# An expert ring of eight slots, row stores moved from GpSimd's queue to ScalarE's, and two norms summed in another order

**Trace summary.** How to read it: one execution, slowest core, us unless ns; L and a number is a source line. 1 busy time by engine, 2 the same in 40 slices (tenths; PEclk the granted TensorE clock), 3 DMA queues, 4 the chain that set the end, 5 groups by cost and what they waited for, 6 DMA issues and landing times.

```text
span 1807.8 us, 30729 instructions
## 1 busy us (share of the span) xinstructions
PE 1620.8 (90%) x12539; PEld 1196.8 (66%) x12539; DVE 466.2 (26%) x1212; ACT 305.4 (17%) x601; POOL 192.0 (11%) x289
## 2 busy tenths in 40 slices
PE   5999999999889989898877999999899888989876
PEld 4868768687568767565655666557777666656664
DVE  3224142241433001000116445551150000000015
ACT  3110110101140111110115222220130111111113
POOL 0100000000002111110120230000003111111120
PEclk9999999999889999999987999998989999998996
DMA  9957384573740977889963330107214768888942
GB/s 355 360 186 263 113 291 138 199 250 119 270 155 7 332 291 271 316 301 388 384 221 106 95 96 1 30 1 276 97 48 151 289 219 307 312 300 326 375 157 89
DMA packets 209333, 383.40 MB, mean 212 GB/s; under 512 B 30799, under 2 KB 77829, under 8 KB 209102
## 3 DMA queue, kind: packets, MB, share of 16 engines
q1 hardware_dynamic: 161300, 325.36, 49.7%
q0 software_dynamic: 35232, 39.76, 6.9%
q10 hardware_dynamic: 12698, 16.75, 2.7%
HBM read 348.83 MB, written 32.77 MB: 211 GB/s over the span
## 4 chain that ended last, share of the span: by engine, by line
PE 51%; DMA 34%; DVE 5%; issue 5%; POOL 2%; ACT 1%; POOLq 1%; SPq 0%; DVEq 0%; ACTq 0%
PE PS L411 47%; DMA y_rows<-arena 32%; POOL arena L1931 1%; PE PS L666 1%; DVE xT L1712 1%; DMA arena<-y_rows,didx 1%; PE PS L455 1%; PE PS L1010 1%; DVE wring L1785 1%; DMA arena<-x_sample 1%; DVE rs L1425 0%; POOL idxc L1927 0%; DVE arena L1693 0%; DVE arena L1871 0%; DMA arena<-h_rows,idxc 0%
## 5 line engine op out<-in xcount | busy, mean ns | idle before, releaser
L411 PE MATMUL PS<-wring,arena 128*64 128x128 f32 (+4 forms) x7136 | 552.5, 317 | 20.8 <-ACT arena L1203 17.1
L411 PEld LDWEIGHTS PS<-wring,arena 128*64 128x64 f32 (+2 forms) x7136 | 390.0, 137 | 165.7 <-issue 129.6
L411 PE MATMUL PS<-hT,wring 128*128 128x260 f32 (+2 forms) x1696 | 371.8, 385 | 10.4 <-ACT hT L1123 9.9
L411 PEld LDWEIGHTS PS<-hT,wring 128*128 128x128 f32 (+1 forms) x1696 | 315.2, 191 | 64.0 <-issue 14.3
L1078 ACT ACTIVATE arena<-PS 128x512 f32<-128x512 f32 (+4 forms) x132 | 86.6, 659 | 754.9 <-PE PS L411 285.3
L1670 DVE TENSOR_TENSOR arena<-arena,PS 128x128 f32<-128x128 f32 x92 | 26.5, 288 | 377.6 <-PE PS L411 271.2
L411 PE MATMUL PS<-arena,wring 128*128 128x260 f32 (+1 forms) x448 | 98.3, 400 | 7.5 <-issue 7.1
L411 PE MATMUL PS<-arena 128*128 128x128 f32 (+5 forms) x512 | 102.2, 400 | 2.2 <-DVE arena L1503 1.3
L411 PEld LDWEIGHTS PS<-arena,wring 128*128 128x128 f32 (+1 forms) x448 | 79.5, 190 | 25.0 <-issue 12.0
L411 PEld LDWEIGHTS PS<-arena 128*128 128x128 f32 (+1 forms) x512 | 70.7, 201 | 36.3 <-issue 21.7
L733 PE MATMUL PS<-shape_tables_sb,arena 128*128 128x128 f32 x192 | 34.7, 308 | 56.7 <-DMA arena<-h_rows,idxc 54.5
(11 more groups left out here) (270 smaller groups left out, 1371.0 us busy)
## 6 DMA issues: line engine op xcount, KB each, us to landing
wring<-moe_w_gate SPq DMA_DIRECT2D x32, 2048.0 KB, 13.6
wring<-moe_w_up SPq DMA_DIRECT2D x32, 2048.0 KB, 18.4
wring<-moe_w_down SPq DMA_DIRECT2D x32, 2048.0 KB, 18.7
wring<-w_ada SPq DMA_DIRECT2D x24, 2048.0 KB, 14.1
wring<-ret_w_in SPq DMA_DIRECT2D x16, 1024.0 KB, 8.7
y_rows<-arena POOLq DMA_DIRECT2D x62, 256.0 KB, 12.3
wring<-state_ret SPq DMA_DIRECT2D x8, 1024.0 KB, 7.9
out_state_s<-wring ACTq DMA_DIRECT2D x8, 1024.0 KB, 10.5
```

What stands on the lines that cost most here:

```text
L411: return pe.matmul(out, lhsT=lhsT, rhs=rhs, start=start, stop=stop)
```

**Old kernel.**

- time, median of 3 runs: 1804.04 us (1795.92 to 1807.42)
- profiled execution: its time / its span: 1809.3 us / 1807.8 us
- TensorE busy / mean granted clock: 1620.8 us (90%) / 0.938
- VectorE, ScalarE, GpSimd busy: 466.2, 305.4, 192.0 us
- DMA, mean over the span: 212 GB/s (383.40 MB)

**Reference program.**

```python
def rmsnorm(x, g):
    y = x * lax.rsqrt(jnp.mean(x * x, axis=-1, keepdims=True) + EPS)
    return y * g
...
    x = x + g1[:, None, :] * y                                   # mixer's residual
    h = modulate(rmsnorm(x, P['norm_ffn_g'][l]), sh2, sc2)       # the norm ahead of the experts
    x = x + g2[:, None, :] * moe_ffn(h, ...)
...
def moe_ffn(...):
    ...                                                          # gates: 2 of 16 experts per token
    hid = jax.nn.silu(jnp.einsum('td,edf->tef', t, w_gate)) * jnp.einsum('td,edf->tef', t, w_up)
    hid = hid * gates.astype(hid.dtype)[..., None]
    routed = jnp.einsum('tef,efd->td', hid, w_down)
    shared = (jax.nn.silu(t @ ws_gate) * (t @ ws_up)) @ ws_down
    return routed + shared
```

**Change tried.** Three things. GpSimd only gathers: ScalarE issues the store of a unit right behind its copy from PSUM, and waits for the previous store itself; gathered rows, transposed rows and output rows get three separate regions of the arena. The ring of expert weights has eight places in place of six: the six slots, a region of the arena (`spare`), and tables that are done with by then (`dead`, in two parts). In the norms ahead of the experts (k = 1 and 4) ScalarE squares each tile of `xT` when its residual is done, GpSimd adds seven of the eight squares, and TensorE sums that one and the eighth; the square root is taken in two halves, and the sample tokens are normalised after the first half of the prompt tokens.

```diff
+        rows, hbt, yout = (arena[:, i * 512:(i + 1) * 512] for i in range(3))
+        spare = arena[:, 3 * 512:3 * 512 + 4096]
...
+        RING = 8
+
+        def place_of(l, k):
+            n = k % RING
+            if n in (4, 5):
+                return "spare" if n == 5 else "dead"
+            return (L[l]["base"] + (n if n < 4 else n - 2)) % 6
+
+        def parts_of(l, k):
+            at = place_of(l, k)
+            if at == "dead":
+                return ((dead[:, 0:3072], 0), (apart.rearrange("p a b -> p (a b)")[:, 0:1024], 3072))
+            return ((spare if at == "spare" else W[:, at, :], 0),)
...
             def norm_sum(k):
                 g = claim(("ss", k), "act")
+                if k in (1, 4):
+                    seven, eighth = (squares_at(k)[:, t, :, :] for t in (0, DT - 1))
+                    pe.wait_ge(seven_summed, k // 3 + 1)
+                    for a in range(2):
+                        mm(g[:, a, 0:HALF], ones, seven[:, a, :], True, False)
+                    pe.wait_ge(sq_ready, (k - (k > 3)) * DT + DT)
+                    for a in range(2):
+                        last = mm(g[:, a, 0:HALF], ones, eighth[:, a, :], False, True)
...
# ScalarE, norm
-                    act.wait_ge(x_updated, x_need)
+                    sq_at = squares_at(k) if k in (1, 4) else hT
                     for t in range(DT):
-                        act.activation(hT[:, t, :, :], xT[:, t, :, :], ACT.Square,
+                        act.wait_ge(x_updated, x_need - DT + t + 1 if k in (1, 4) else x_need)
+                        act.activation(sq_at[:, t, :, :], xT[:, t, :, :], ACT.Square,
                                        scale=D ** -0.5).then_inc(sq_ready, 1)
...
# ScalarE, one unit
                     copy_rows(b + 2)
                     act.wait_ge(s["y_done"], b + 1)
                     if not first:
-                        act.wait_ge(s["y_free"], b)
-                    cp(ysb[0][:, 0:512], psY).then_inc(s["yout_ready"], 1)
+                        act.wait_ge(s["stored"], b * 16)
+                    cp(yout, psY).then_inc(s["yout_ready"], 1)
+                    act.wait_ge(s["yout_ready"], b + 2)
+                    y_rows = y_dram.rearrange("(b t) (h c) -> b h t c", t=UNIT, h=2)
+                    dst = y_rows[b] if isinstance(b, int) else y_rows[bass.ds(b, 1)].rearrange("a h t c -> (a h) t c")
+                    act.dma_start(dst, yout).then_inc(s["stored"], 16)
...
# GpSimd
+            def sum_squares(k):
+                sq_at = squares_at(k)
+                flat4 = lambda t: sq_at[:, t, :, :].rearrange("p a b -> p (a b)")
+                for t in range(1, DT - 1):
+                    pool.wait_ge(sq_ready, (k - (k > 3)) * DT + t + 1)
+                    last = pool.tensor_tensor(flat4(0), flat4(0), flat4(t), ALU.add)
...
                 gather(0)
                 pool.wait_ge(s["th_done"], 1)
                 gather(1)
-                pool.wait_ge(s["th_done"], 2)
-                gather(2)
-                store(0)
                 last = pool.value_load(units[0:1, NE:NE + 1], min_val=NE - 1, max_val=MAXUNIT - 1)
-                with pool.Fori(1, last) as b:
-                    pool.wait_ge(s["stored"], b * 16)
-                    pool.sem_inc(s["y_free"], 1)
+                with pool.Fori(0, last) as b:
                     pool.wait_ge(s["th_done"], b + 2)
                     gather(b + 2)
-                    store(b)
...
# SyncE, expert weights
-                for k in range(6):
-                    if k == 4:
-                        sp.wait_ge(group_done, last_group[load_no[("wsu", l)]])
-                        sp.dma_start(hT..., A["shared_w_down"][l]...).then_inc(s["wsd_in"], 16)
+                for k in range(4):
                     free_slot(s["prior"] + k)
                     fetch(k)
+                sp.wait_ge(s["sc_filled"], 1)
+                fetch(4)
+                sp.wait_ge(s["rows_out"][0], 48)
+                sp.wait_ge(s["rows_out"][1], 32)
+                fetch(5)
+                sp.wait_ge(group_done, last_group[load_no[("wsu", l)]])
+                sp.dma_start(hT..., A["shared_w_down"][l]...).then_inc(s["wsd_in"], 16)
+                for k in (6, 7):
+                    free_slot(s["prior"] + k - 2)
+                    fetch(k)
                 sp.wait_ge(s["route_ready"], 1)
-                for e in range(2, NE):
-                    hi = sp.value_load(units[0:1, e - 2:e - 1], min_val=e - 1, max_val=MAXUNIT)
-                    sp.wait_ge(s["gate_done"], hi * 2)
-                    fetch(3 * e)
...
+                for k in range(RING, 3 * NE):
+                    e, j = (k - RING) // 3, (k - RING) % 3
+                    if j == 0:
+                        hi = sp.value_load(units[0:1, e:e + 1], min_val=e + 1, max_val=MAXUNIT)
+                    sp.wait_ge(s[("gate_done", "up_done", "y_done")[j]], hi if j == 2 else hi * 2)
+                    fetch(k)
```

More of the change, by code:

```diff
@@ L202, in build @@
         ysb = [c2(D) for _ in range(2)]
+        rows, hbt, yout = (arena[:, i * 512:(i + 1) * 512] for i in range(3))
+        hbt = hbt.rearrange("p (j n) -> p j n", j=4)
+        spare = arena[:, 3 * 512:3 * 512 + 4096]
         sg = c2(FE)
@@ L278, in build @@
         slot_in = [sem(f"slot_in{i}") for i in range(6)]
+        side_in = {n: sem(f"{n}_in") for n in ("dead", "spare")}
         group_done = sem("group_done")
@@ L285, in build @@
             sem(n) for n in ("squares_ready", "h_scaled", "h_ready", "h_sample_ready"))
+        seven_summed, rms_ready = sem("seven_squares_summed"), sem("rms_ready")
         q_ready, k_ready, ks_ready, st_updated, o_ready, oc_ready, osq_ready, y_ready = (
@@ L292, in build @@
         outs_done = sem("latents_out")
+        row_in = [sem(f"expert_rows_in{i}") for i in range(10)]
         L = []
@@ L296, in build @@
                      "th_done gate_done up_done y_done ht_done hb_ready sg_ready hid_ready hidT_ready yout_ready first_weighted "
-                     "gathered stored y_free wsd_in idxc_ready idxc_seen comb_ready").split()
+                     "gathered stored wsd_in idxc_ready idxc_seen comb_ready").split()
             d = {n: sem(f"{n}_{l}") for n in names}
-            for n, k in (("rows_out", 2), ("got", 10)):
+            d["got"] = row_in
+            for n, k in (("rows_out", 2),):
                 d[n] = [sem(f"{n}{i}_{l}") for i in range(k)]
@@ L335, in state_rows, with chunk, landing @@
             return dram[0, :, h, t * P:(t + 1) * P, :].rearrange("b p v -> p b v")
+        RING = 8
[9 more added lines that the diff above has]
+            return ((spare if at == "spare" else W[:, at, :], 0),)
+        def chunk(l, k, i):
+            for part, first in parts_of(l, k):
+                if 0 <= i * 512 - first < part.shape[1]:
+                    return part[:, i * 512 - first:i * 512 - first + 512]
+        def landing(l, k):
+            at = place_of(l, k)
+            if isinstance(at, str):
+                n, each = 6 * l + k // RING + 1, 32 if at == "dead" else 16
+                return side_in[at], n * each
+            return slot_in[at], L[l]["counts"][at] + 16 * (k // RING + 1)
         def h_tile(t, i):
@@ L355, in qpr, with squares_at @@
             return Carve(tail(3).region, NPAGE * PW + 2 * HALF)(2, HALF) if r % 2 else qpr0
+        def squares_at(k):
+            return hT if k == 1 else hq
         def Ps():
@@ L476, in norm_sum @@
                 g = claim(("ss", k), "act")
+                if k in (1, 4):
[6 more added lines that the diff above has]
+                        last = mm(g[:, a, 0:HALF], ones, eighth[:, a, :], False, True)
+                    last.then_inc(group_done, 1)
+                    return
                 for t in range(DT):
@@ L485, in wait_h @@
             def wait_h(k):
-                pe.wait_ge(hs_ready, k + 1)
+                if k not in (1, 4):
+                    pe.wait_ge(hs_ready, k + 1)
                 h_seen[:] = [k, 0]
@@ L660, in moe @@
                 for i in range(5):
+                    if i == 4:
+                        pe.wait_ge(hs_ready, nk + 1)
                     g = flat(claim(("ht", l, i), "act"))
@@ L709, in moe @@
                 s["prior"] = len(loads)
+                s["counts"] = list(slot_count)
                 wait_taken(range(8))
@@ L727, in shared_down @@
                     last.then_inc(group_done, 1)
-                rows, hbt = hblk[0], hbT[0].rearrange("p t n -> p (t n)")[:, 0:4 * P].rearrange("p (j n) -> p j n", j=4)
                 def turn_rows():
@@ L734, in turn_rows, with project_chunk @@
                     last.then_inc(s["th_done"], 1)
-                def project_chunk(out, w, c):
+                def project_chunk(out, m, c):
                     for k in range(DT):
@@ L741, in project_chunk @@
                             last = mm(out[UNIT * h:UNIT * h + UNIT, c * P:(c + 1) * P],
```

(101 more changed lines are left out.)

4 lines of the change are left out of this document (removed).

**Forecast.** The prediction took the chain through the stores of unit outputs, 578 us or 32% of the span, as the bound, with TensorE idle 54.5 us for gathered rows. Sum: 1804 - 50 - 14 = 1740 us, range 1712 to 1778.

**After the run.** New time over old: 1.0192, so slower.

The changed kernel takes 1839.92 us (median of 4 runs, 1839.58 to 1842.24) against 1804.43 us for the kernel before in the same session: ratio 1.0192, 95% interval 1.017 to 1.0215. It is slower by 35 us; 1740 us was forecast.

A forecast was written before the change was run, and what follows sets the result against it.

The forecast's parts named there:

- 50 us off the expert loops: Two routed-expert loops: nearly all 54.5 us of TensorE's waits for gathered rows go, 5 us taken back; net about -50 us.
- 14 us off two norms: Norms ahead of the experts: fewer late accumulations, squares overlapping residuals; about 7 us off 13 us, twice, -14 us.
- the 5 us that the prediction took back: Expert loops: loss allowed for weights now coming late and for ScalarE waiting for the previous store before its copy.
- the 12.3 us that the page gave on GpSimd's: Expert loops: a store's time read from the profile before, taken as about equal to a unit's 11.8 us.
- a unit's 11.8 us of matmuls: Expert loops: what TensorE itself needs for one unit where nothing is late, 708.59 less 696.82.
- TensorE would no longer wait for gathered rows: Expert loops: with ScalarE issuing stores the gather waits for none, so nearly all 54.5 us of TensorE's idle time go.
- The other side: Expert loops: ScalarE's stores land in 16 us, each unit some 3 us longer, near 1930 us; slower by over 1% 0.06.
- Two extra ring slots: Expert weight ring: weights would come late notwithstanding the two extra slots; no size of its own, named within the 5 us.
- A layer was counted as 23 units: Expert loops: 192 row transposes, four for each of 48 gathers, read as 23 units a layer, 46 units in all.

**Why the prediction was wrong.**

The forecast was 1740 us: 50 us off the expert loops, 14 us off two norms. Measured were 1839.9 us after against 1804.4 us before.

**Main cause.** The step that failed is the 5 us that the prediction took back for late weights and for ScalarE's wait for the previous store. It priced a store on ScalarE's queue at the 12.3 us that the page gave on GpSimd's, and found that to be about a unit's 11.8 us of matmuls. On ScalarE's queue the same 256 KB landed after about 15 us (10.4 to 17.7 for the 36 of 46 stores that held up ScalarE). ScalarE works in order, so the next unit's silu stands behind that wait, and TensorE behind the silu: it stood 85.1 us for it, against 17.1 us before, and 19.6 us for late weights, against none.

The store is slow by its shape. The destination's outermost dimension is the two halves of a row (each 64 pieces of 2 KB), and the trace shows the packets of such a store two at a time, on two engines that also have their part of the weight loads to carry; the rate falls to plateaus of 50 GB/s at a share of 0.13, two of sixteen engines, with late weights and store packets in them. With the store cut into two transfers whose outermost dimension is 64 rows, on the same queue and with the same bytes, it landed in 5.7 us and the kernel took 1694.2 us, 146 us less. With it cut into two transfers by columns, so that two halves stay outermost, the kernel took 1889.9 us. With the uncut store issued by GpSimd on its own queue it took 1739.9 us. So the loss comes from this shape on ScalarE's queue: 64 rows outermost are fast on the same queue, and the same shape costs less on GpSimd's. That there is one transfer and not two is not the cause.

The Trainium skill has this as a rule, in "DMA: Bandwidth & Descriptors", section "Why a DMA increments its semaphore by 16 and not by 1": a transfer uses the largest number of engines up to 16 that divides the slowest dimension of both its access patterns. For 128 partitions into two halves that makes 2, and for 64 rows 16; the trace agrees, with store packets two at a time in the first case and up to 16 in the second. It also says that on ScalarE's queue these are always the lowest-numbered engines, while on GpSimd's, for a transfer that uses fewer than 16, the starting engine moves round from one transfer to the next. That could explain a part of the 100 us between the two queues; no run here shows which engines were used. On GpSimd's queue the store's data also goes in packets of 4 KB and not of 2 KB, and the landing is 12.4 us; what each of these is worth was not separated.

**What the sum left out between two stores.** There is one output buffer, so ScalarE copies a unit's rows out only when the previous store has landed, and then issues the next. From the landing at 647.38 us to the end of the next issue at 648.67 us that takes 1.3 us. An estimate from this and from a landing of 15.3 us, the median of those that held up ScalarE: 16.6 us for a unit; layer 0 took 16.4 us for one (343.5 us over 21 steps). At the 12.3 us that the prediction used, the same working gives 13.6 us, already 1.8 us above the 11.8 us of matmuls. And the 12.3 us was a median over 62 stores, 16 of them at the start of the kernel; the 46 of the loops landed in 13.3 us (8.9 to 16.0) before the change.

**What two slow engines cost the weights.** Layer 0's loop, from its first output copy to its last, took 318.7 us before, 343.5 us after and 277.5 us with the store in halves of rows (layer 1: 344.5, 364.1 and 290.3 us). At 50 GB/s for two engines, one engine moves 25 GB/s. An estimate from that, if all stores use the same two engines: of the 40 loads of 2 MB that are still to come when the loop begins, each engine carries 5.2 MB, or 210 us; the two that also carry 22 stores have 2.9 MB more, 115 us, and with the gathers' 0.4 MB they come to 340 us, the length of the loop. In layer 0 weights came late as well (19.6 us of waits), at a mean DMA share of no more than 0.79 from 600 to 870 us, against 0.97 with the store in halves of rows. In layer 1 none came late, and what TensorE waited for was the silu (50.8 us).

**Point by point.**

- TensorE would no longer wait for gathered rows: right. 54.5 us went to a few tenths of a microsecond.
- 5 us would be lost to late weights and to ScalarE's wait for the store: wrong, this is the mis-sized term. Together the two waits grew from 17.1 to 104.7 us.
- The stores' whole worth was put at those 54.5 us of TensorE's waits: too little. With the store in halves of rows the two loops took 95.4 us less than before the change, since the 17.1 us for the silu went too; the granted clock from 600 to 870 us was 0.99 in place of 0.96. What makes up the rest was not separated.
- 1740 us was reached with the uncut store on GpSimd's queue (1739.9 us), but by luck: TensorE still stood 37.8 us for the silu there, where 5 us had been allowed, and the mean granted clock was 0.956 in place of 0.938.
- The norms would give 14 us: right in kind, measured 11 us, on top of the store in halves of rows. What follows the sums on VectorE, reciprocal and scaling, takes as long as before, and while GpSimd's additions run some of VectorE's small additions last up to 1.2 us where 0.16 us was usual.
- The other side was named by its mechanism, stores that land in 16 us and hold up ScalarE's activations, and priced at 3 us for each unit, 1930 us in all. The landing was close; a unit got about 1 us longer (layer 0: 343.5 us less 318.7 us over 21 steps is 1.2 us). Before the change the store, the next gather and the next store already followed one another, with 2.9 us between a landing and the end of the next issue (690.28 to 693.16 us), so the later landing cost less than its whole difference. This side was given 6 chances in 100, with nothing in the sum that asked how many DMA engines a store uses.
- Two extra ring slots: they had no term of their own in the sum. With six slots and the rest of the change the kernel took 1865.3 us, 25 us more; beside the store in halves of rows this was not tried.
- A layer was counted as 23 units; it is 22 in one and 24 in the other, 46 in all, which changes nothing.

The balance: the loops of both layers are 44.4 us longer (24.8 and 19.6), the norms 11 us shorter, which makes +33 us; the two profiled executions differ by 29.5 us, the medians by 35 us.

**What to carry to other kernels.**

A transfer that moves to another queue has to be priced anew, by its shape on that queue: look at the outermost dimension of source and destination. Here 64 in place of two was worth 146 us, even at the price of a second issue. In a trace the sign is a plateau of the DMA share well under one while something waits for a landing; a share of 0.13 is what two busy engines of sixteen give. An engine that does the compute in order should not wait for a landing ahead of work that another engine needs. And a median landing on the page can mix stores of different places: take it for the line that matters.

**What the runs showed of the hardware that was not expected.**

- The chain of waits gave the stores 32% of the span before and 29% after, though they had become the worse limit: part of their cost appears as late weights and as TensorE's matmuls at a lower granted clock (mean 0.932, against 0.959 with the store in halves of rows), and the chain puts those down elsewhere.
- A few slow stores hold back the loads beside them: in layer 0's loop of the changed kernel, 541 of the 741 packets in the plateaus of 50 GB/s are late parts of weight loads, at the rate of two engines of sixteen.
- The same store is 528 packets on GpSimd's queue and 130 on ScalarE's, but the count misleads: 464 of the 528 are of 8 or 4 bytes, and the data goes in 64 packets of 4 KB there and in 128 of 2 KB on ScalarE's queue. With the same destination the kernel took 1739.9 us from GpSimd's queue and 1839.9 us from ScalarE's.
